# RWKV core of a three-layer kernel: the eight tiles written out on TensorE only

## Chip, cores and metric

The kernel runs on one core of one Trainium2 chip, as one program. The metric is the device time of one execution in microseconds (us), the median over several executions; lower is better. The engines are TensorE (PE; its weight loads are listed apart as PEld), VectorE (DVE), ScalarE (ACT), GpSimd (POOL) and SyncE (SP). Each has its own instruction stream, and they meet only in semaphores: an operation adds to one with `then_inc`, and `wait_ge` holds an engine until a semaphore has reached a value.

## The reference, cut to what matters

Two blocks follow one another, on x of 512 tokens by 1024 channels: a first block with an RWKV-7 layer and a latent-attention layer, each with its feed-forward network, and a second block with pooling, windowed attention and a feed-forward network. The change touches the RWKV recurrence alone, of 16 heads with 64 channels:

```python
def _rwkv7_step(S, inp):
    r, w, k, v, a, b = inp
    sa = jnp.einsum('bhvk,bhk->bhv', S, a)
    S = S * w[:, :, None, :] + sa[..., None] * b[:, :, None, :] + v[..., None] * k[:, :, None, :]
    y = jnp.einsum('bhvk,bhk->bhv', S, r)
    return S, y
```

It is run over the tokens one after the other (`lax.scan`). Behind it, y is normalised per head, a bonus term (r, k and v) is added, the sum is multiplied by a gate and then by `w_o`. The decay w, the rate a and the gate come from small two-step products (64 to 160 wide in the middle) with tanh or sigmoid.

## The kernel before

Channels lie on the 128 partitions and tokens in the free dimension, so the RWKV layer is eight tiles (DT = 8) of two heads each. The recurrence of a tile is computed in chunks of 64 tokens: the eight chunks of both heads go side by side, as 64x64 products in float32. In each chunk a triangular matrix is inverted in five levels, and then the state is carried over the chunks one after the other.

On every engine the tiles are a software pipeline. TensorE runs, for tile j, `core(j)` and then `front(j + 1, j)`. VectorE, ScalarE and GpSimd have functions of the same shape, and SyncE loads each tile's small weights.

`core(j)` on TensorE:
- for level 1 to 5 and the two heads p: the product L1555 (from GpSimd's masked `off` and VectorE's transposed `inv`), which ScalarE copies into `prod`; then L1577 (from `prod`), which VectorE adds into `inv_t` at L1075 and transposes at L1079. In level 1, L1566 stands between them; it needs all eight masks.
- between the levels, work for the next tile q = j + 1: in level 1 the key norms (L1475, from `k_sq`, which ScalarE makes at L575) and the decay product (L1479), in levels 2 and 3 the rate and gate products (L1483, L1487, L1488), in level 5 the bonus sums (L1494).
- then L1599, L1608, L1614, L1626, L1628 and L1639, and the carry of the state: for chunk 1 to 7, L1658 from the state before, VectorE's L1124, and L1662 into the output. From chunk 2 on each step waits for `state_ready`, six waits in a tile.

`front(q, last)` on TensorE: three transposes (L1501), the mean of the last tile's output (L1537), the transpose of v, and the score products L1531, with the variance of the last tile (L1541) among them. VectorE's `masks(q)` takes the scores (L1034) and seeds the inverse; behind it comes `gated_output(last)`: five operations in a row, L1053 (a reciprocal), L1055, L1057, L1061 and L1064, the last of which raises `tile_done`. Then VectorE's `core` begins with L1075 of level 1. ScalarE waits for `tile_done` ahead of `k_sq` of the next tile, in level 1.

Tiles 0 to 6 are an engine loop on TensorE, as on VectorE and ScalarE. `front(0)` ahead of the loop and `core(7, False)` behind it are written out. In this text the tiles are counted from the first to the eighth, so the loop's seven passes are tiles 1 to 7, and the `j` of the code is one less.

In the loop, a wait's value depends on the loop's register. `count` turns a value into a register, and `fixed_wait` puts a wait for the constants, long since met, ahead of the wait proper.

Of the kernel before, what the change touches and what calls it, by code (L numbers as in the profile page):

```python
# [29 lines left out]
DT = D // P  # L30
# [3 lines left out]
NCH = T // CHUNK  # L34
# [15 lines left out]
LEVELS = 5  # L50
# [142 lines left out]
def build(nc, dram, out_d):  # L193
    with ExitStack() as ctx:
# [164 lines left out]
        def fixed_wait(eng):  # L359

            eng.wait_ge(const_loaded, 32)
# [1049 lines left out]
        def _(pe):  # L1413
# [47 lines left out]
            for phase in ("r", "k", "v"):  # L1461
                q, _, src = MIXES[phase]
# [7 lines left out]
            def cols(c, n=P):  # L1470
                return slice(c * n, (c + 1) * n)
# [21 lines left out]
                pe.wait_ge(rkr_ready, q + 1)  # L1493
                pe.matmul(bank[7][:, :], const("head_ones"), rkr[:, :], start=True, stop=True).then_inc(rkrsum_ready, 1)  # L1494

            def count(value):
                return value if isinstance(value, int) else pe.to_reg(value)

            def turn(b, src):
                for c in range(TT):  # L1500
                    mm = pe.transpose(bank[b][:, cols(c)], src[:, cols(c)], const("ident"))  # L1501
                mm.then_inc(turned, 1)

            def front(q, last=None):

                for b, signal, src in ((0, adec_ready, a_dec), (1, bdec_ready, b_dec), (2, kdec_ready, k_dec)):
                    pe.wait_ge(signal, q + 1)
                    turn(b, src)
                pe.wait_ge(vs_ready, q + 1)
                pe.wait_ge(bonus_ready, q + 1)  # L1510
                if last is not None:
                    mean_of(last)
                pe.wait_ge(ggate_ready, q + 1)
                turn(3, v_s)
                fixed_wait(pe)
                pe.wait_ge(rdec_ready, q + 1)
                for p, n in SCORES:
                    left, right = ((b_dec, a_dec), (b_dec, r_dec), (k_dec, a_dec), (k_dec, r_dec))[n]
                    if (p, n) == (1, 0):
                        if last is not None:  # L1520
                            variance_of(last)
                        all_natural = count(q * 4 + 4)
                        fixed_wait(pe)
                        pe.wait_ge(natural, all_natural)
                    if last is not None and (p, n) == (0, 3):
                        fixed_wait(pe)
                        pe.wait_ge(ystd_ready, last + 1)
                    for c in range(TT):
                        for h in range(2):
                            chunk = cols(2 * c + h, CHUNK)  # L1530
                            mm = pe.matmul(bank[4 - 4 * p + n][HP[h], cols(c, CHUNK)], left[HP[p], chunk],  # L1531
                                           right[HP[p], chunk], start=True, stop=True)
                    mm.then_inc(scored, 1)

            def mean_of(j):
                pe.wait_ge(y_ready, j * 2 + 2)
                pe.matmul(bank[7][:, :], const("head_mean"), y_t[:, :], start=True, stop=True).then_inc(mean_done, 1)  # L1537

            def variance_of(j):
                pe.wait_ge(devsq_ready, j + 1)  # L1540
                pe.matmul(bank[7][:, :], const("head_mean"), y_sq[:, :], start=True, stop=True).then_inc(var_done, 1)  # L1541

            def core(j, ahead=True):
                q = j + 1
                for lv in range(1, LEVELS + 1):
                    for p in range(2):
                        b = 4 - 4 * p
                        inverse_before = count(j * 2 * LEVELS + (2 * (lv - 1) + p + 1))
                        blocks_off = count(j * 2 * LEVELS + (2 * (lv - 1) + p + 1))
                        fixed_wait(pe)  # L1550
                        pe.wait_ge(off_ready, blocks_off)
                        pe.wait_ge(inv_ready, inverse_before)
                        for c in range(TT):
                            for h in range(2):
                                mm = pe.matmul(bank[b][HP[h], cols(c, HEAD)], off[p][HP[h], c, :], inv[p][HP[h], c, :],  # L1555
                                               start=True, stop=True)
                        mm.then_inc(z_done, 1)
                    if lv == 1:

                        all_masked = count(j * 8 + 8)  # L1560
                        fixed_wait(pe)
                        pe.wait_ge(masked, all_masked)
                        for c in range(TT):
                            for p in range(2):
                                for h in range(2):
                                    mm = pe.matmul(bank[7][HP[h], cols(2 * c + p, HEAD)], ak[p][HP[h], c, :],  # L1566
                                                   v_nat[HP[h], c, HP[p]], start=True, stop=True)
                        mm.then_inc(x_done, 1)
                    for p in range(2):
                        b = 4 - 4 * p  # L1570
                        fixed_wait(pe)
                        pe.wait_ge(prod_ready, j * 2 * LEVELS + (2 * (lv - 1) + p + 1))
                        if lv > 1:
                            pe.wait_ge(invt_ready, j * 2 * LEVELS + (2 * (lv - 2) + p + 1))
                        for c in range(TT):
                            for h in range(2):
                                mm = pe.matmul(half_blocks(bank[b + 2][HP[h], cols(c, HEAD)], lv, 1),  # L1577
                                               prod[p][HP[h], c, :], half_blocks(inv_t[p][HP[h], c, :], lv, 1),
                                               start=True, stop=True)
                        mm.then_inc(grown, 1)  # L1580

                    if ahead and lv == 1:
                        pe.wait_ge(x_ready2, j + 1)
                        key_norms(q)
                        decay_product(q)
                    elif ahead and lv == 2:
                        rate_product(q)
                    elif ahead and lv == 3:
                        gate_product(q)
                    elif ahead and lv == 5:  # L1590
                        bonus_sums(q)
                fixed_wait(pe)
                pe.wait_ge(invt_ready, j * 2 * LEVELS + 2 * LEVELS)
                pe.wait_ge(x_ready2, j + 1)
                for b, src in ((4, a_nat), (5, x_nat)):
# [3 lines left out]
                                mm = pe.matmul(bank[b][HP[h], cols(2 * c + p, HEAD)], inv_t[p][HP[h], c, :],  # L1599
                                               src[HP[h], c, HP[p]], start=True, stop=True)  # L1600
                    mm.then_inc(wu_done, 1)
                fixed_wait(pe)
                pe.wait_ge(w_ready, j + 1)

                for h in range(2):
# [9 lines left out]
                                           rb[p][HP[h], c, :], start=True, stop=True)  # L1615
                mm.then_inc(rhat_done, 1)

                fixed_wait(pe)
                pe.wait_ge(u_ready, j + 1)
                if ahead:  # L1620
                    pe.wait_ge(bonus_ready, q + 1)
# [8 lines left out]
                mm.then_inc(gain_done, 1)  # L1630

                if ahead:
                    fixed_wait(pe)
                    pe.wait_ge(ggate_ready, q + 1)
                for src, scores in ((u_nat, rb), (v_nat, rk)):
                    for c in range(TT):
# [3 lines left out]
                                               scores[p][HP[h], c, :], start=(c == 0 and src is u_nat), stop=False,  # L1640
                                               skip_group_check=True)
                mm.then_inc(y_inner, 1)
                both_halves, tile_number = count(j * 2 + 2), count(j + 1)
                fixed_wait(pe)
                pe.wait_ge(tr_ready, both_halves)
                pe.wait_ge(rhat_ready, both_halves)
                pe.wait_ge(gain_ready, both_halves)
                pe.wait_ge(y_inner, tile_number)
                for ch in range(1, NCH):
                    if ch > 1:  # L1650
                        before_chunk = pe.to_reg(j * (NCH - 2) + (ch - 1)) if ahead else (NCH - 2) * j + ch - 1
                        fixed_wait(pe)
                        pe.wait_ge(state_ready, before_chunk)
                    before = gain if ch == 1 else states
                    at_ch = 0 if ch == 1 else ch
                    if ch < NCH - 1:
                        for p in range(2):
                            mm = pe.matmul(bank[ch % 2][HP[p], 0:HEAD], trans[HP[p], cols(ch, HEAD)],  # L1658
                                           before[HP[p], at_ch, :], start=True, stop=True)
                        mm.then_inc(carried, 1)  # L1660
                    for p in range(2):
                        mm = pe.matmul(bank[Y_BANKS[ch % 2]][HP[p], cols(ch // 2, CHUNK)], before[HP[p], at_ch, :],  # L1662
                                       r_hat[HP[p], cols(ch, CHUNK)], start=False, stop=(ch >= NCH - 2),
                                       skip_group_check=True)
# [5 lines left out]
            gate_product(0)  # L1670
            bonus_sums(0)
            front(0)
            with pe.Fori(0, DT - 1) as j:
                core(j)
                front(j + 1, j)
            core(DT - 1, False)
# [95 lines left out]
            with pe.Fori(0, 4) as j:  # L1772
# [22 lines left out]
                for t in range(8):  # L1795
                    p, n = t % 2, t // 2
# [155 lines left out]
```

## Time and profile before

| What | Value |
|---|---|
| three timed executions | 2703.95, 2709.41, 2716.04 us, median 2709.41 |
| profiled execution, its own time | 2716.26 us |
| its span, from the first to the last instruction | 2714.5 us |
| mean granted clock of TensorE | 0.882 of full speed |
| busy share: TensorE, its weight loads, VectorE, ScalarE, GpSimd | 90%, 68%, 51%, 37%, 2% |
| instructions | 39248 |

The RWKV core lies between about 229 and 667 us of the span. Row times are microseconds from the start of the span; the duration of a group (xN) is from its first start to its last end. "Idle before" in square brackets is the time that the engine stood idle ahead of the group, with what ended it; "issue" stands where the profile shows nothing that it waited for. PEclk is the granted clock of TensorE as a share of full speed: 1.00 is 2.4 GHz, 0.50 is 1.2 GHz.

### The profile page before, as it was taken

The numbers are of one execution on the slowest core, as the hardware profiler recorded it, in microseconds if no ns is written. First come the engines' busy times: TensorE is split into PE (matmuls) and PEld (weight loads), VectorE is DVE, ScalarE is ACT, GpSimd is POOL, SyncE is SP. The second block draws the span as 40 slices with busy tenths as digits, with TensorE's granted clock in tenths as the row PEclk, the third lists the DMA queues.
The fourth block names the chain that finished last, engine by engine and source line by source line (L and its number), as shares of the span: only waits on it lengthen the run. The fifth ranks groups of instructions, "written<-read, shape, count | busy, mean of one in ns | idle before, by whom it ended". The sixth has DMA issues, their size and how long they took to land.

```text
span 2714.5 us, 39248 instructions
## 1 busy us (share of the span) xinstructions
PE 2434.7 (90%) x14870; PEld 1838.7 (68%) x14870; DVE 1370.8 (51%) x2180; ACT 1007.8 (37%) x1581; POOL 57.1 (2%) x84
## 2 busy tenths in 40 slices
PE   5988878787799999779999899999786899999998
PEld 3866666665578888555455678888563588788886
DVE  4465565664374545564444274545535433444444
ACT  4564333431352323344344352323324443432222
POOL 0001111111000000000000000000000000000000
PEclk8996686877899999886667999999896799999999
DMA  3210000000423232110001123232120033232321
GB/s 123 94 49 7 5 6 6 6 5 2 149 76 102 93 101 81 51 32 14 15 19 51 62 78 101 93 101 81 58 74 0 22 94 106 89 100 93 98 90 60
DMA packets 53839, 168.94 MB, mean 62 GB/s; under 512 B 6992, under 2 KB 12240, under 8 KB 53584
## 3 DMA queue, kind: packets, MB, share of 16 engines
q1 hardware_dynamic: 53712, 167.08, 18.9%
q8 instruction: 99, 1.62, 0.3%
q14 instruction: 28, 0.23, 0.0%
HBM read 164.96 MB, written 2.10 MB: 62 GB/s over the span
## 4 chain that ended last, share of the span: by engine, by line
PE 79%; DVE 13%; ACT 4%; issue 3%; DMA 0%; DVEq 0%; SPq 0%; ACTq 0%
PE bank L1429 57%; PE bank L1724 2%; PE bank L1555 2%; PE bank L1448 2%; PE bank L1747 2%; PE bank L1741 2%; PE bank L1727 1%; DVE rstd L834 1%; PE bank L1789 1%; PE bank L1577 1%; PE bank L1781 1%; PE bank L1501 1%; PE bank L1599 1%; DVE x L852 1%; DVE tmp L849 1%
## 5 line engine op out<-in xcount | busy, mean ns | idle before, releaser
L1429 PE MATMUL bank<-a_hi,w_hi 128*128 128x512 f32 x1504 | 605.2, 402 | 42.2 <-DVE w_lo L828 20.6
L1429 PE MATMUL bank<-a_hi,w_lo 128*128 128x512 f32 x1504 | 590.6, 393 | 0.0
L1429 PE MATMUL bank<-a_lo,w_hi 128*128 128x512 f32 x1504 | 590.2, 392 | 0.0
L828 DVE TENSOR_TENSOR w_lo<-w_raw,w_hi 128x1024 fp32r<-128x1024 f32 (+3 forms) x336 | 371.8, 1109 | 319.1 <-ACT w_hi L458 313.1
L458 ACT ACTIVATE w_hi<-w_raw 128x1024 fp32r<-128x1024 f32 (+3 forms) x336 | 320.3, 958 | 181.6 <-PE bank L1429 179.5
L1429 PEld LDWEIGHTS bank<-a_hi,w_hi 128*128 128x128 f32 x1504 | 285.2, 190 | 123.6 <-issue 41.6
L1429 PEld LDWEIGHTS bank<-a_hi,w_lo 128*128 128x128 f32 x1504 | 285.8, 190 | 63.6 <-issue 6.5
L1429 PEld LDWEIGHTS bank<-a_lo,w_hi 128*128 128x128 f32 x1504 | 285.4, 190 | 60.1
L1429 PE MATMUL bank<-b_hi,w_hi 128*128 128x512 f32 x688 | 277.8, 404 | 18.2 <-DVE b_lo L886 18.2
L1429 PE MATMUL bank<-b_hi,w_lo 128*128 128x512 f32 x688 | 268.8, 391 | 0.0
L1429 PE MATMUL bank<-b_lo,w_hi 128*128 128x512 f32 x688 | 268.7, 390 | 0.0
L1429 PEld LDWEIGHTS bank<-b_hi,w_hi 128*128 128x128 f32 x688 | 129.5, 188 | 55.4 <-issue 20.2
L1429 PEld LDWEIGHTS bank<-b_hi,w_lo 128*128 128x128 f32 x688 | 129.6, 188 | 30.5 <-issue 4.6
L1429 PEld LDWEIGHTS bank<-b_lo,w_hi 128*128 128x128 f32 x688 | 129.6, 188 | 27.2
L1448 PE MATMUL bank<-sq,consts 128*128 128x512 f32 x186 | 103.5, 654 | 47.7 <-ACT sq L464 47.7
L1555 PEld LDWEIGHTS bank<-rw_inv,rw_off 64*64 64x64 f32 x1280 | 63.6, 194 | 68.7 <-issue 68.7
L1555 PE MATMUL bank<-rw_inv,rw_off 64*64 64x64 f32 x1280 | 71.3, 286 | 41.4 <-issue 26.6
L698 ACT ACTIVATE b_hi<-tmp 128x512 f32 (+1 forms) x66 | 41.7, 632 | 172.0 <-DVE tmp L1193 172.0
L689 ACT ACTIVATE gconv<-gpad,vecs 128x512 f32<-128x512 f32 x44 | 35.9, 817 | 184.5 <-DVE gpad L1178 184.5
L1724 PE MATMUL bank<-kf,qf 96*128 96x128 f32 (+3 forms) x128 | 78.5, 710 | 13.7 <-DVE qf L1262 13.2
L1448 PEld LDWEIGHTS bank<-sq,consts 128*128 128x128 f32 x186 | 35.7, 205 | 80.4 <-issue 50.4
L626 ACT ACTIVATE rw_prod<-bank 128x256 f32<-128x256 f32 x80 | 30.7, 383 | 141.6 <-PE bank L1555 140.8
(284 smaller groups left out, 3136.9 us busy)
## 6 DMA issues: line engine op xcount, KB each, us to landing
w_raw<-in_f0gu SPq DMA_DIRECT2D x44, 512.0 KB, 3.3
w_raw<-in_f1gu SPq DMA_DIRECT2D x44, 512.0 KB, 3.3
w_raw<-in_f2gu SPq DMA_DIRECT2D x44, 512.0 KB, 3.3
w_raw<-in_f0dn SPq DMA_DIRECT2D x16, 512.0 KB, 3.3
w_raw<-in_f1dn SPq DMA_DIRECT2D x16, 512.0 KB, 3.3
w_raw<-in_mix SPq DMA_DIRECT2D x16, 512.0 KB, 3.3
w_raw<-in_f2dn SPq DMA_DIRECT2D x16, 512.0 KB, 3.3
w_raw<-in_in SPq DMA_DIRECT2D x10, 512.0 KB, 3.3
```

What stands on the lines that cost most here:

```text
L458: act.activation(w_hi[r][:, 0:n, :], raw[r][:, 0:n, :], ACT.Copy).then_inc(w_high[r], 1)
L626: act.activation(prod[p][:, :, :], bank[4 - 4 * p][:, 0:TT * HEAD].rearrange("p (c n) -> p c n", c=TT), ACT.Copy).then_inc(prod_ready, 1)
L689: act.activation(gconv[:, :], gpad[:, 2:T + 2], ACT.Identity, scale=column(vecs, base + 2, 4 * ft), bias=column(vecs, base + 3, 4 * ft))\
L698: act.activation(tile(opnd["b"][0], 2 * i + r // 2), tmp[(r // 2) % 2][:, :], ACT.Copy)\
L828: dve.tensor_tensor(w_lo[r][:, 0:n, :], raw[r][:, 0:n, :], w_hi[r][:, 0:n, :].bitcast(F32), ALU.subtract).then_inc(w_split[r], 1)
L834: dve.reciprocal(rstd[:, :], std[:, :]).then_inc(rstd_ready, 1)
L1429: mm = pe.matmul(bank[r][:, :], w[r][:, k, :], a[:, k, :], start=(k == 0 and n == 0), stop=(k == kt - 1 and n == 2))
L1448: mm = pe.matmul(bank[7][:, :], const("ones"), sq[(first + j) % 2][:, :], start=(j == 0), stop=(j == n - 1))
L1555: mm = pe.matmul(bank[b][HP[h], cols(c, HEAD)], off[p][HP[h], c, :], inv[p][HP[h], c, :], start=True, stop=True)
L1724: pe.matmul(bank[4 + p][:, 0:n], qf[p][0:QK, cols(b)], kf[p][0:QK, 0:n], start=True, stop=False, skip_group_check=True)
L1741: mm = pe.transpose(bank[6][:, cols(c)], prob[t % 4][:, cols(c)], const("ident"))
L1747: mm = pe.matmul(bank[7][HP[p], c * P:T], v_tok[p][:, c, :], prob_t[p][:, c, c * P:T], start=(c == 0), stop=(c == TT - 1), skip_group_chec ...
```

## The change

On TensorE the loop over the seven tiles becomes a Python loop, so that the code of each is written out, one after the other. The numbers of tiles in the wait values are then constants; `count` and the register forms fall away, and with them all twelve `fixed_wait` lines of `front` and `core`. What is computed, the order of the matmuls and the semaphores are the same. VectorE, ScalarE, GpSimd and SyncE are untouched and keep their loops.

```diff
@@ front
                 turn(3, v_s)
-                fixed_wait(pe)
                 pe.wait_ge(rdec_ready, q + 1)
...
-                        all_natural = count(q * 4 + 4)
-                        fixed_wait(pe)
-                        pe.wait_ge(natural, all_natural)
+                        pe.wait_ge(natural, q * 4 + 4)
                     if last is not None and (p, n) == (0, 3):
-                        fixed_wait(pe)
                         pe.wait_ge(ystd_ready, last + 1)
@@ core
-                        inverse_before = count(j * 2 * LEVELS + (2 * (lv - 1) + p + 1))
-                        blocks_off = count(j * 2 * LEVELS + (2 * (lv - 1) + p + 1))
-                        fixed_wait(pe)
-                        pe.wait_ge(off_ready, blocks_off)
+                        inverse_before = j * 2 * LEVELS + (2 * (lv - 1) + p + 1)
+                        pe.wait_ge(off_ready, j * 2 * LEVELS + (2 * (lv - 1) + p + 1))
                         pe.wait_ge(inv_ready, inverse_before)
...
-                        all_masked = count(j * 8 + 8)
-                        fixed_wait(pe)
-                        pe.wait_ge(masked, all_masked)
+                        pe.wait_ge(masked, j * 8 + 8)
...
-                        fixed_wait(pe)
                         pe.wait_ge(prod_ready, j * 2 * LEVELS + (2 * (lv - 1) + p + 1))
...
-                fixed_wait(pe)
                 pe.wait_ge(invt_ready, j * 2 * LEVELS + 2 * LEVELS)
                 pe.wait_ge(x_ready2, j + 1)
...
-                fixed_wait(pe)
                 pe.wait_ge(w_ready, j + 1)
...
-                fixed_wait(pe)
                 pe.wait_ge(u_ready, j + 1)
                 if ahead:
                     pe.wait_ge(bonus_ready, q + 1)
...
                 if ahead:
-                    fixed_wait(pe)
                     pe.wait_ge(ggate_ready, q + 1)
...
-                both_halves, tile_number = count(j * 2 + 2), count(j + 1)
-                fixed_wait(pe)
-                pe.wait_ge(tr_ready, both_halves)
-                pe.wait_ge(rhat_ready, both_halves)
-                pe.wait_ge(gain_ready, both_halves)
-                pe.wait_ge(y_inner, tile_number)
+                pe.wait_ge(tr_ready, j * 2 + 2)
+                pe.wait_ge(rhat_ready, j * 2 + 2)
+                pe.wait_ge(gain_ready, j * 2 + 2)
+                pe.wait_ge(y_inner, j + 1)
                 for ch in range(1, NCH):
                     if ch > 1:
-                        before_chunk = pe.to_reg(j * (NCH - 2) + (ch - 1)) if ahead else (NCH - 2) * j + ch - 1
-                        fixed_wait(pe)
-                        pe.wait_ge(state_ready, before_chunk)
+                        pe.wait_ge(state_ready, j * (NCH - 2) + (ch - 1))
@@ the tiles
             front(0)
-            with pe.Fori(0, DT - 1) as j:
+            for j in range(DT - 1):
                 core(j)
                 front(j + 1, j)
             core(DT - 1, False)
```

## Rows read from the trace of the kernel before

**Rows 1.** Who waited for whom, 229 to 627 us: total us, times, longest us.

```profile
PE bank L1555 <- issue: 26.6, 6, 4.7
```

**Rows 2.** Timeline of all engines, turn into the second tile: start, duration, engine, line.

```profile
286.15 0.93 PE L1531 MATMUL bank<-rw_r_dec,rw_k_dec 64*64 64x64 f32 x32
...
288.23 0.74 DVE L1034 TENSOR_TENSOR rw_rk<-bank,consts 128x256 f32<-128x256 f32 x2
...
291.80 1.97 PE L1555 MATMUL bank<-rw_inv,rw_off 64*64 64x64 f32 x32 [4.71 <-issue]
...
295.17 0.69 DVE L1064 TENSOR_TENSOR z_t<-rw_k_inv,v_t 128x512 f32 x1
295.24 1.92 PE L1577 MATMUL bank<-rw_inv_t,rw_prod 64*64 64x32 f32 x32
...
297.08 2.07 PE L1475 MATMUL bank<-rw_k_sq,consts 128*128 128x512 f32 x2
```

**Rows 3.** The same timeline, turn into the third tile.

```profile
349.43 0.74 DVE L1034 TENSOR_TENSOR rw_rk<-bank,consts 128x256 f32<-128x256 f32 x2
...
352.43 1.97 PE L1555 MATMUL bank<-rw_inv,rw_off 64*64 64x64 f32 x32 [4.15 <-issue]
...
355.82 1.09 PE L1577 MATMUL bank<-rw_inv_t,rw_prod 64*64 64x32 f32 x32
...
356.11 0.69 DVE L1064 TENSOR_TENSOR z_t<-rw_k_inv,v_t 128x512 f32 x1
...
357.78 1.12 PE L1475 MATMUL bank<-rw_k_sq,consts 128*128 128x512 f32 x2 [0.87 <-ACT rw_k_sq L575]
```

**Rows 4.** The same timeline, turn into the eighth tile, which is written out.

```profile
626.94 0.86 PE L1531 MATMUL bank<-rw_r_dec,rw_k_dec 64*64 64x64 f32 x29
...
627.70 0.63 PE L1555 MATMUL bank<-rw_inv,rw_off 64*64 64x64 f32 x15
...
629.01 0.74 DVE L1034 TENSOR_TENSOR rw_rk<-bank,consts 128x256 f32<-128x256 f32 x2
...
629.90 1.15 PE L1566 MATMUL bank<-rw_v_nat,rw_ak 64*64 64x64 f32 x32 [0.62 <-DVE rw_rk L1034]
...
635.47 0.69 DVE L1064 TENSOR_TENSOR z_t<-rw_k_inv,v_t 128x512 f32 x1
...
636.99 1.97 PE L1555 MATMUL bank<-rw_inv,rw_off 64*64 64x64 f32 x32 [5.03 <-DVE rw_inv L1079]
```

**Rows 5.** Stretches from L1475 to L1494, tiles 1 to 7; last: levels 2 to 5, tile 8.

```profile
core 0: us, PE busy (x), PEclk, DMA share, GB/s
236.44:263.74 27.30, 24.79 (x269) 0.50 0.03 8
297.08:324.30 27.22, 24.71 (x268) 0.50 0.03 8
357.78:379.44 21.66, 18.08 (x267) 0.77 0.04 11
413.03:440.30 27.27, 24.76 (x269) 0.50 0.03 8
473.99:495.70 21.71, 18.13 (x266) 0.76 0.04 11
528.72:548.27 19.55, 14.96 (x266) 0.96 0.04 12
582.48:603.49 21.01, 17.44 (x266) 0.79 0.01 2
636.99:652.22 15.23, 14.50 (x256) 0.50 0.01 2
```

**Rows 6.** The chain that ended last, third tile: a single wait, then a state step.

```profile
357.01 0.73 ACT rw_k_sq L575
357.74 0.04 issue
357.78 1.12 PE bank L1475 x2
...
389.29 0.29 DVE rw_states L1124
389.58 0.14 issue
389.72 0.35 PE bank L1658 x4
```

More of the change, by code:

```diff
@@ L1494, in bonus_sums @@
                 pe.matmul(bank[7][:, :], const("head_ones"), rkr[:, :], start=True, stop=True).then_inc(rkrsum_ready, 1)
-            def count(value):
-                return value if isinstance(value, int) else pe.to_reg(value)
             def turn(b, src):
```

## The prediction

> **What bounds the kernel now.** I read the list of waits of the RWKV core first, then the timeline around the turn from one tile to the next, then the granted clock by stretch, and last the chain of work that ended last for the short waits inside a tile.
>
> The waits name what the change aims at: before the first triangular product of a tile (L1555) TensorE stands idle for "issue", that is for nothing that the profile can name, 6 times, 26.6 us in all, 4.7 us at most [rows 1]. The loop runs seven times, so it jumps back six times: this is the jump. The second tile shows one: the last score products end at 287.08 us and L1555 starts at 291.80 us, though all that it needs is there [rows 2]. The entry to the eighth tile is the counter-example and the key to this prediction. It lies behind the loop's end, is already written out, and L1555 starts there at once, the moment the scores end [rows 4].
>
> The reader should now ask who else is late at the turn. VectorE masks the scores (L1034, start and duration added) until 288.97, 350.17 and 629.75 us in the three turns shown, and then works off five operations of the tile just finished (`gated_output`, L1053 to L1064), the last of which ends at 295.86, 356.80 and 636.16 us [rows 2 to 4]. Only then can VectorE take the first growth step of the new tile, and only then, because ScalarE waits for `tile_done`, is the squared key made on which TensorE's L1475 waits. So at a turn the VectorE tail, 6.4 to 6.9 us, is longer than the stall, 4.0 to 4.7 us, and runs beside it. The eighth tile proves it: without a stall TensorE does L1555, L1566 and L1577 early and then stands idle for 5.03 us for VectorE [rows 4]. The stall is mostly not removed by the change; it is moved behind L1577.
>
> **What the place of the idle time does to the clock.** TensorE's granted clock is at one of two levels, 1.2 or 2.4 GHz (0.50 or 1.00 in the rows). Ahead of each turn it is at 2.4, and after each idle time of over 4 us it is at 1.2: L1555 takes 1.97 us behind the stall in the second and third tiles and behind the 5.03 us in the eighth [rows 2 to 4]. What differs is how long it stays low. In the third tile L1577 is already at 2.4 GHz (1.09 us) and L1475 too (1.12 us); in the second they take 1.92 and 2.07 us [rows 2, 3]. By stretch, from L1475 to the bonus sums at L1494: tiles 1, 2 and 4 run the whole stretch at 0.50 and take 27.30, 27.22 and 27.27 us, tiles 3, 5, 6 and 7 run at 0.76 to 0.96 and take 21.66, 21.71, 19.55 and 21.01 us [rows 5]. The means are 27.26 and 20.98: **a tile that comes to L1475 with the low clock costs 6.28 us more.** No tile that was low at L1475 recovered before L1494: three of three, and the eighth, which has no L1475 but alternates L1555 and L1577, stayed at 0.50 to the end of them [rows 5]. The four that recovered did so while L1555 and L1566 ran, ahead of L1475.
>
> After the change L1555 and L1566 run before the idle time, at the high clock, and the idle time lies directly ahead of L1475. What lifted the clock in four tiles now comes before the fall. Both written-out turns say what follows: tile 1, entered from straight code, and tile 8 were low for the stretch behind [rows 5].
>
> **The change part by part**, against the profiled execution's own 2716.26 us (span 2714.5 and 1.8 around it; the median of the three timed runs is 2709.41, 6.85 lower).
>
> *The stall*: 6 jumps removed, 26.6 us nominally [rows 1]. Of it arrives what the path behind gains. From the end of the masks to L1475 it is 8.11 us in the second tile (low clock, L1577 is late as well) and 7.61 us in the third [rows 2, 3]. Without a stall, VectorE's tail takes 6.41 us [rows 4], and from L1064's end to L1475 it is 0.98 us where ScalarE sets it [rows 3], together 7.39 us. So 0.72 us for each of the two low tiles and 0.22 us for each of the four others: **-2.3 us**. The other 24 us are hidden by VectorE's tail; if that cover were gone they would be the gain.
>
> *The clock*: all six tiles behind a removed jump come to L1475 low, two did already, four are new: 4 x 6.28 = **+25.1 us**. Bounds: 0 (the mix stays) and -2 x 6.28 = -12.6 (none is low).
>
> *The waits*: the `fixed_wait` lines and the register counts go. Where two or more waits stood, `fixed_wait` was one of them; where now one wait stands, the matmul may carry it itself. The chain shows both sorts: from ScalarE's squared key to L1475, one wait, 0.04 us; from VectorE's new state to L1658, `fixed_wait` and one other, 0.14 us [rows 6]. The state carry waits six times a tile in sequence with nothing else to do: 6 x 8 x 0.10 = **-4.8 us**. Bounds: 0 if the 0.14 belongs to VectorE's signal and not to the wait's form, and -4.8. I take the full value, since both rows end in a TensorE matmul of this loop. L1555, L1577 above level 1, L1599 and L1626 keep two waits, so nothing there; L1566, L1608 and the score products become single, but TensorE or VectorE is busy with other work when they come, so 0.
>
> *Added*: TensorE's program is seven tiles longer, fetched in order. The turn into tile 8 and the code behind it show no gap from fetching [rows 4], so 0; the bound on the other side is stalls like the old ones, 6 x 4.7 us, in places where nothing hides them. The semaphore values are the same, and the three engines that keep loops still wait on the same signals; SyncE's tile loads wait for `lora_done` and `bonus_ready` and are a tile ahead, so they move with the rest.
>
> Sum: 2716.26 - 2.3 + 25.1 - 4.8 = 2734.3 us. The three timed runs lie about 6 us apart, one tile's price. If that is a tile more or fewer in the low state, the changed kernel, in which all are low, gives 2734 whatever the run; if it lies elsewhere in the program, the same sum on the median gives 2727.4. I take the middle, **2731 us**, slower by 0.8%.
>
> **The rivals.** A change under about 0.5% (13.5 us, 2696 to 2723) can't be told from none here.
>
> *The mix of clocks stays.* Two tiles of six low, as now: 2716.3 - 7.1 = 2709 us, or 2702 on the median. For it: when the clock came back differed from tile to tile for the same work. Against: the four recoveries needed L1555 and L1566 behind the idle time. With three to five low tiles the time is 2715 to 2728. Chance of two or three low tiles: 0.2.
>
> *The clock recovers everywhere, faster.* The place is L1475 to L1555 of level 2: if these lift the clock, all six tiles run as the four did: 2716.3 - 7.1 - 12.6 = 2697 us, 2690 on the median. It decides from the point where at most one tile of six stays low. Against it stand the three low stretches of 27.2 to 27.3 us at 0.50. Chance 0.08.
>
> *The jump is what the tile waits for, faster.* The 26.6 us go and the state waits with them: 2716.3 - 26.6 - 4.8 = 2685 us. It needs VectorE's tail to shrink with the stall, and tile 8 shows it does not. Chance 0.06. Beside it a rule: the Trainium skill, in "Runtime: NRT & Kernel Launch", section "Instruction fetch mechanics", says that a taken branch out of the fetched window stalls until its target is fetched, and that kernels prefer full unrolling for this. By that rule the change is worth those 2685 us; the trace agrees on the stall itself, 26.6 us at six jumps, and not on who waits for it.
>
> *Fetching straight code stalls.* Slower still: six gaps of 4.7 us on the path, 2734 + 28 = 2762 us. The fall into tiles 1 and 8 speaks against. Chance 0.04.
>
> The forecast, at least four tiles of six low, has 0.62. Slower: 0.62 + 0.04 = 0.66; same: 0.2; faster: 0.08 + 0.06 = 0.14. The range reaches from the mix on the median, 2702, to the forecast with a tile and a little more on top, 2742; the likeliest case's own range is 2721 to 2740.
>
> **What would show it.** Right: no "issue" idle time ahead of L1555 at the turns; L1475 preceded by about 5 us of idle ended by ScalarE; all stretches from L1475 to L1494 near 27.3 us at 0.50; 0.04 us in place of 0.14 in the state steps, their period 0.70 and not 0.80. Wrong: stretches of 21 us with a clock of 0.8 behind the moved idle time, or L1064 ending earlier than 6.4 us behind the masks.

## The result, and the profile after

The changed kernel takes 2729.07 us (median of 14 executions) against 2709.71 us before: ratio 1.0073, interval 1.0056 to 1.0089. It is slower by 0.7%, where 2731 us and +0.8% were forecast. The profiled execution took 2733.60 us, span 2731.8 us; the forecast's sum for it had been 2734.3. One of the 14 executions, 3489.62 us at a mean granted clock of 0.625, was a slow one and is left out of the ratio; without it the median is 2729.06 us.

In the new listing L1555 is L1546, L1566 is L1555, L1577 is L1565, L1531 is L1524, L1658 is L1638 and L1662 is L1642; L1475 and L1494 kept their numbers, and so did all lines of the other engines.

The list of waits in the same stretch as [rows 1], total us, times and longest us:

```profile
PE bank L1475 <- ACT rw_k_sq L575: 32.3, 6, 5.4
ACT rw_k_sq L575 <- DVE z_t L1064: 28.6, 6, 4.8
...
PE bank L1546 <- DVE rw_inv L1043: 1.9, 7, 0.3
```

No row "PE bank L1546 <- issue" is left: the six stalls, 26.6 us, are gone. In their place stand six waits of TensorE for ScalarE's squared key, 32.3 us, and ScalarE in turn waits for VectorE's L1064. The timeline of the turn into the second tile, to be read beside [rows 2] and [rows 4]:

```profile
286.39 0.86 PE L1524 MATMUL bank<-rw_r_dec,rw_k_dec 64*64 64x64 f32 x29
...
287.15 0.63 PE L1546 MATMUL bank<-rw_inv,rw_off 64*64 64x64 f32 x15
...
288.47 0.74 DVE L1034 TENSOR_TENSOR rw_rk<-bank,consts 128x256 f32<-128x256 f32 x2
...
289.26 1.15 PE L1555 MATMUL bank<-rw_v_nat,rw_ak 64*64 64x64 f32 x32 [0.53 <-DVE rw_rk L1034]
290.24 1.07 PE L1565 MATMUL bank<-rw_inv_t,rw_prod 64*64 64x32 f32 x32
...
294.94 0.69 DVE L1064 TENSOR_TENSOR z_t<-rw_k_inv,v_t 128x512 f32 x1
...
295.84 0.72 ACT L575 ACTIVATE rw_k_sq<-k_t,tvec 128x512 f32 x1 [4.79 <-DVE z_t L1064]
...
296.71 2.04 PE L1475 MATMUL bank<-rw_k_sq,consts 128*128 128x512 f32 x2 [5.39 <-ACT rw_k_sq L575]
```

Level 1 now runs at the high clock (L1565 1.07 us) directly behind the scores, is done at 291.31 us, and then TensorE waits for VectorE's tail, which ends at 295.63 us, 6.42 us behind the masks. L1475 then takes 2.04 us: the clock has fallen in the idle time. The granted clock from L1475 to L1494, tiles 1 to 7 (columns as in [rows 5]):

```profile
237.56:264.79 27.23, 24.71 (x269) 0.50 0.03 8
296.71:323.90 27.19, 24.68 (x267) 0.50 0.03 8
357.13:384.31 27.18, 24.67 (x266) 0.50 0.03 8
416.21:443.40 27.19, 24.68 (x267) 0.50 0.03 8
476.61:503.80 27.19, 24.68 (x267) 0.50 0.03 8
535.70:562.88 27.18, 24.68 (x266) 0.50 0.03 8
596.08:623.26 27.18, 24.67 (x266) 0.50 0.01 1
```

Where [rows 5] had three low stretches and four at 0.76 to 0.96, all seven are at 0.50. Tiles 2 to 7 together took 138.42 us before and take 163.11 us now: +24.7 us.

The chain that ended last, two state steps of the second tile, beside [rows 6]:

```profile
334.14 0.29 DVE rw_states L1124
334.43 0.04 issue
334.48 0.36 PE bank L1638 x4
334.83 0.03 issue
334.86 0.29 DVE rw_states L1124
335.15 0.04 issue
335.19 0.36 PE bank L1638 x4
```

From VectorE's state to the product it is 0.04 us now, and a step takes 0.72 us in place of 0.80.

### The profile page after: what moved, and what is told of

Same layout as the page of the kernel before. It is cut to its first block, busy times and chain, and to the rows that moved or that the text cites. A ratio compares the mean times of both kernels' runs of the same rounds, so it can differ in the third digit from the quotient of the medians.

```text
span 2731.8 us, 38975 instructions
## 1 busy us (share of the span) xinstructions
PE 2450.1 (90%) x14870; PEld 1840.7 (67%) x14870; DVE 1368.4 (50%) x2180; ACT 1006.0 (37%) x1581; POOL 55.2 (2%) x84
## 4 chain that ended last, share of the span: by engine, by line
PE 79%; DVE 13%; ACT 4%; issue 3%; DVEq 0%; DMA 0%; SPq 0%; ACTq 0%
PE bank L1429 57%; PE bank L1704 2%; PE bank L1448 2%; PE bank L1546 2%; PE bank L1727 2%; PE bank L1721 1%; PE bank L1707 1%; DVE rstd L834 1%; PE bank L1769 1%; PE bank L1586 1%; PE bank L1761 1%; DVE rw_k_clamp L1053 1%; PE bank L1565 1%; PE bank L1783 1%; PE bank L1498 1%
## 5 line engine op out<-in xcount | busy, mean ns | idle before, releaser
L1429 PEld LDWEIGHTS bank<-b_lo,w_hi 128*128 128x128 f32 x688 | 129.7, 189 | 27.2
L1546 PEld LDWEIGHTS bank<-rw_inv,rw_off 64*64 64x64 f32 x1280 | 67.7, 203 | 50.2 <-issue 48.4
L1546 PE MATMUL bank<-rw_inv,rw_off 64*64 64x64 f32 x1280 | 76.5, 297 | 15.5 <-DVE rw_inv L1079 10.9
L1075 DVE TENSOR_TENSOR rw_inv_t<-bank,rw_inv_t 128x128 f32<-128x128 f32 x80 | 22.5, 281 | 117.2 <-PE bank L1565 116.3
```

Source lines behind the costliest of these rows:

```text
L1429: mm = pe.matmul(bank[r][:, :], w[r][:, k, :], a[:, k, :], start=(k == 0 and n == 0), stop=(k == kt - 1 and n == 2))
```

## The experiments

All were timed beside the kernel before, in 4 to 10 executions each; where microseconds of profiled executions are compared, it is said. Theory A is the prediction's: the place of the idle time sets the clock of the tile.

**Work in the idle time.** The repeated product writes a bank that nobody reads before it is overwritten.

```diff
                         mm.then_inc(grown, 1)
+                    if lv == 1 and j:
+                        for _ in range(5):
+                            for c in range(TT):
+                                for p in range(2):
+                                    for h in range(2):
+                                        pe.matmul(bank[1][HP[h], cols(2 * c + p, HEAD)], ak[p][HP[h], c, :],
+                                                  v_nat[HP[h], c, HP[p]], start=True, stop=True)
```

> The changed kernel with work put in the moved idle time: behind level 1 of each tile but the first, TensorE repeats the product v_nat by ak five times (80 matmuls, about 5 us at the high clock) into a bank that nobody reads; the results are the same. Theory A (the place of the idle time sets the clock): TensorE comes to L1475 at 1.00, the stretches from L1475 to L1494 take about 21 us in place of 27.2, so 6 x 6.28 = 38 us less than the changed kernel: 2696 us against its 2733.6 in the profile, below the kernel before. Theory B (the longer straight program costs time by its fetching): the program is longer still, so 2734 us or more, stretches unchanged at 0.50. Theory C (the low clock is chance, tied to no place): stretches of both sorts, 2700 to 2734.

Measured: 2687.97 us, ratio 0.9898 (0.9851 to 0.9944) to the kernel before; 2688.47 us in the profile, 45 us less than the changed kernel. One turn, then all six stretches from L1475 to L1494:

```profile
450.66 4.86 PE L1575 MATMUL bank<-rw_v_nat,rw_ak 64*64 64x64 f32 x160
456.20 1.10 PE L1475 MATMUL bank<-rw_k_sq,consts 128*128 128x512 f32 x2 [0.69 <-ACT rw_k_sq L575]
```

```profile
293.00:315.75 22.75, 19.94 (x267) 0.67 0.04 11
347.55:370.25 22.70, 19.93 (x267) 0.67 0.04 10
402.11:423.99 21.88, 18.31 (x267) 0.75 0.04 10
456.20:477.67 21.47, 17.89 (x266) 0.77 0.04 11
510.55:531.75 21.20, 17.63 (x266) 0.78 0.04 12
564.79:585.63 20.84, 17.26 (x266) 0.80 0.01 2
```

L1475 runs high in all six tiles (1.10 us), and the six stretches take 130.8 us, 32 of the 45 us less than in the changed kernel. Two things that the expectation had not counted add to it: the eighth tile, which is filled too, takes 4.8 us less from its masks to L1064, and tile 1, which is not filled, came high to L1475 and takes 2.9 us less to L1494. The program is longer still and the time falls, so theory B, that straight code costs by its fetching, is out; theory C, chance, would have left some of the six tiles low at L1475, and none was. 4.9 us of useless matmuls a tile make the kernel faster than both.

**Written out, with the waits of before.** Only the Python loop and constant values; each `fixed_wait` stays.

```diff
-                        before_chunk = pe.to_reg(j * (NCH - 2) + (ch - 1)) if ahead else (NCH - 2) * j + ch - 1
+                        before_chunk = (NCH - 2) * j + ch - 1
...
-            with pe.Fori(0, DT - 1) as j:
+            for j in range(DT - 1):
                 core(j)
                 front(j + 1, j)
```

> TensorE's tiles written out as in the changed kernel, but every fixed_wait line left in. Theory A: the clock doesn't depend on them, so all stretches from L1475 to L1494 stay at 27.2 us and 0.50, and only the state steps get their 0.10 us back, 6 x 8 x 0.10 = 4.8 us more than the changed kernel: 2738 us, with 0.14 and not 0.04 ahead of the state products. Theory D (the waits' form is what slowed the kernel): back to the kernel before, 2709 us.

Measured: 2739.05 us, ratio 1.0089 (1.0058 to 1.0120). So the waits' form is not what slowed the kernel. By the medians this run is 10 us above the changed kernel, twice the 4.8 expected, though the intervals of the two to the kernel before overlap. The chain that ended last, second tile:

```profile
327.52 0.85 issue
328.38 0.35 PE bank L1658 x4
328.72 0.02 issue
328.75 0.29 DVE rw_states L1124
329.04 0.14 issue
329.18 0.35 PE bank L1658 x4
```

The 0.14 us are back in each step, a step takes 0.80 us again. The 0.85 us ahead of the first step, where `fixed_wait` and four other waits stand, is in this tile alone: the other seven have 0.14 there, as has the changed kernel in all eight. So it is 0.7 us once and not the price of five waits; its cause stays open. More lies in the clock behind the carry of the state. From the first to the last transpose L1501 (L1498 in the changed kernel) the seven tiles take 31.3 us here, at 0.62 to 0.65, and 24.8 us in the changed kernel, where four of the seven run at 1.00 and take 2.8 us each; why they are all low here was not tested. In the profiles tile 1, which came high here (20.80 us at 0.80 against 27.23), makes up for these 6.4 us. The stretches of tiles 2 to 7 are 27.2 us, as expected.

**A loop, with its jump in the idle time.** Only level 1 of tile 1 is written out, ahead of the loop; the loop stays, and the stall is moved.

```diff
+            levels(0, 1, 1)
             with pe.Fori(0, DT - 1) as j:
                 core(j)
                 front(j + 1, j)
+                levels(j + 1, 1, 1)
```

`levels(j, 1, 1)` is level 1 of tile j, taken out of `core`, which now begins with L1475. The waits keep their form, their values counted into registers.

> The kernel before, with its loop on TensorE and its fixed_wait lines, but the loop's turn put behind level 1: the first level of tile 1 stands ahead of the loop, and each pass begins with L1475 and ends with the first level of the next tile. So the jump and its fetch fall into the time in which TensorE would wait for VectorE, and nothing is written out. Theory A: no stall ahead of level 1, the idle time lies directly ahead of L1475, the clock is low there in all six tiles, stretches 27.2 us; the time is that of the written-out form with fixed_wait, 2738 us. Theory B (straight code is what costs): a loop of the same length as before, so 2709 to 2716 us.

Measured: 2736.33 us, ratio 1.0079 (1.0053 to 1.0104). A loop with six jumps and its old waits loses as much as the written-out form with its old waits (2739.05 us). Its turn into the second tile and its six stretches:

```profile
291.51 1.10 PE L1579 MATMUL bank<-rw_inv_t,rw_prod 64*64 64x32 f32 x32
296.15 0.69 DVE L1064 TENSOR_TENSOR z_t<-rw_k_inv,v_t 128x512 f32 x1
...
297.82 2.07 PE L1475 MATMUL bank<-rw_k_sq,consts 128*128 128x512 f32 x2 [5.21 <-ACT rw_k_sq L575]
```

```profile
297.82:325.04 27.22, 24.71 (x267) 0.50 0.02 7
358.74:385.94 27.20, 24.70 (x266) 0.50 0.03 7
419.89:447.10 27.21, 24.70 (x267) 0.50 0.03 7
479.41:503.66 24.25, 21.21 (x266) 0.64 0.03 8
536.67:563.88 27.21, 24.71 (x267) 0.50 0.02 7
597.62:624.83 27.21, 24.70 (x266) 0.50 0.00 0
```

The jump is inside the 5.2 us and costs nothing there: from the masks to L1475 it is 7.41 us in the second tile, against 7.50 in the changed kernel, which has no jump. Five stretches are low throughout; the fourth recovered part of the way, the only one of all the runs that was low at L1475 and did.

**The squared key without waiting for VectorE's tail**, on the changed kernel.

```diff
-                            if not isinstance(j, int):
-                                act.wait_ge(tile_done, j)
                             prep_inputs(j + 1)
```

> The changed kernel, but ScalarE doesn't wait for tile_done ahead of the squared key of the next tile (the buffers that it writes were last read by work that ScalarE has already waited for). Theory A: L1475 and L1479 run directly behind level 1 at the high clock, inside the idle time, so the low stretch begins with L1546 of level 2: it loses their 4.0 us, six times 4.2 us or 25 us less than the changed kernel, 2708 us; if the idle time that is left (about 3 us) no longer lowers the clock, 2696 to 2700. Theory B: only the 2.1 us of the two products at the high clock are hidden, 13 us less, 2721 us.

Measured: 2699.66 us, ratio 0.9948 (0.9925 to 0.9972), 29 us below the changed kernel by the medians, where 25 were expected. The time alone would also fit the other case of the expectation, 2696 to 2700 us with the clock no longer lowered; the rows decide against it. Its listing has the lines two lower (L1473 is L1475, L1544 is L1546):

```profile
284.06 1.10 PE L1473 MATMUL bank<-rw_k_sq,consts 128*128 128x512 f32 x2 [0.49 <-ACT rw_k_sq L575]
285.08 1.12 PE L1477 MATMUL bank<-lora_wa,lora 64*128 64x512 f32 x2
288.71 1.50 PE L1544 MATMUL bank<-rw_inv,rw_off 64*64 64x64 f32 x32 [2.50 <-DVE rw_inv L1077]
```

Both products run high inside the idle time; 2.50 us of it are left, and the clock falls behind them (0.52 from L1544 to the bonus sums); the stretches from L1473 to L1492 are alike in all six tiles, 27.2 to 27.4 us at 0.60 to 0.62. What is gained lies ahead of them: from the masks to the key norms it is 2.60 us in place of 7.50, six times 4.9 us, or 29.

**The same edit on the kernel before**, with its loop.

> The kernel before, with its loop and its fixed_wait lines, and only ScalarE's wait for tile_done taken away. Theory A: the stall at the jump (4.0 to 4.7 us) still holds level 1 back until L1064 is nearly done, so L1475 comes 0 to 1 us earlier a tile: 2704 to 2711 us, and what writing out is worth on this footing (changed kernel with the early key: 2699.7 us) is 5 to 11 us. Rival: the early key alone is worth its 32 us in the loop as well: about 2680 us.

Measured: 2704.17 us, ratio 0.9990 (0.9969 to 1.0011). One turn (lines two lower than before):

```profile
290.43 1.97 PE L1553 MATMUL bank<-rw_inv,rw_off 64*64 64x64 f32 x32 [4.02 <-issue]
...
294.24 0.69 DVE L1062 TENSOR_TENSOR z_t<-rw_k_inv,v_t 128x512 f32 x1
...
295.40 1.13 PE L1473 MATMUL bank<-rw_k_sq,consts 128*128 128x512 f32 x2 [0.17 <-ACT rw_k_sq L575]
```

The stall is there and level 1 ends only when the tail does, so the early key has next to nothing to win, although the key norms come high in all six tiles. On this footing writing out is worth 4.5 us by the medians, just under the 5 to 11 expected, and the two intervals overlap by a little, so that much is not shown.

**Every wait of a tile filled**, on the changed kernel: the first experiment, and the product once more ahead of L1483, ahead of L1487 and in level 5 between the heads.

```diff
+                        if lv == 5 and p == 1:
+                            warm(1)
...
                     elif ahead and lv == 2:
+                        warm(1)
                         rate_product(q)
                     elif ahead and lv == 3:
+                        warm(1)
                         gate_product(q)
```

> The changed kernel with the same repeated product in the idle time behind level 1 (five times) and once more (16 matmuls, about 1 us) in each of the three shorter waits of a tile: ahead of L1483, ahead of L1487 and in level 5 between the two heads. Theory A: with the first filling alone the clock comes high to L1475 and falls later, at L1487 (stretches 20.8 to 22.8 us at 0.67 to 0.80); with the waits filled too it stays high, stretches near 19.6 us as the best tile of the kernel before had, so about 2 us less for each of six tiles, 2676 us in the profile. Rival: each filling delays what waits behind it, and the clock falls anyway: 3 x 7 x up to 1 us more, 2688 to 2709 us.

Measured: 2670.64 us, ratio 0.9865 (0.9836 to 0.9894). That is 17 us below the first experiment; the profiled execution took 2668.22 us, where 2676 were expected. One of its stretches; all seven take 19.02 us at 1.00:

```profile
288.23:307.25 19.02, 17.29 (x362) 1.00 0.04 13
```

**Early key and filled waits**: the two together, with the product twice behind L1479 in place of the five times, and five times in the eighth tile.

> The changed kernel with both: ScalarE's squared key doesn't wait for tile_done, and the repeated product stands behind L1479 (twice, 2 us of the 2.5 us that are left idle there), once in each of the three shorter waits, and five times in the eighth tile's idle time. Theory A: the low stretch that the early key still had (22.7 us at 0.52 from L1546 of level 2 to L1494) runs high, 6 us less a tile, six tiles: 2694.6 - 36 = 2659 us in the profile. Rival: the early key and the filling give the same microseconds, so no more than the better of the two, 2688 us.

Measured: 2645.12 us, ratio 0.9767 (0.9740 to 0.9793), 65 us faster than before (2710.42 us beside it) and 84 us than the changed kernel by the medians; the fastest of all. One of its stretches, which now holds VectorE's tail as well:

```profile
282.02:303.79 21.77, 19.57 (x427) 1.00 0.04 11
```

The stretch from the early key took 27.37 us at 0.60 without filling and 21.77 us at 1.00 with it, and the gain adds to that of the early key: alone the two save 58 and 29 us against the changed kernel, together 84. The rival, that both give the same microseconds, is out.

## Why the prediction was right

*The stall is hidden by VectorE's tail.* Right: the stalls, 26.6 us, are gone and six waits of 5.4 us have come. The turn from the masks to L1475 is 7.50 us in the second tile, where 7.39 was forecast: the tail 6.42 as in tile 8 (6.41), and ScalarE's part 1.08 in place of 0.98. Over the six turns it was 46.76 us before and is 44.91 us now, so the gain was 1.9 us and not 2.3.

*The clock.* Right in size and in place from L1475 to L1494: +24.7 us against +25.1. That the place is the cause is shown from both sides: a loop with the jump moved into the same place loses as much, and work put there takes the loss away. The step "no tile that was low at L1475 recovered before L1494" is too strong as a law: one stretch of the loop with the moved jump did, at 24.25 us. The prediction also says that L1555 and L1566 are what lifted the clock in four tiles. No run separates these products from others, so that part stays argued. And it has no term for the clock behind L1494, which moved as well: from the first to the last transpose L1501 seven tiles took 29.6 us before and take 24.8 now, as four of them run high.

*Tile 1 as a witness* was weaker than it was made. It came low in the changed kernel, as forecast, but high to L1475 in six of the seven other runs (its stretch took 20.80 us in the one with `fixed_wait` kept). Ahead of its L1475 there is no idle time of 5 us, so it says little about the tiles that have one; tile 8 and the recoveries carry the argument.

*The waits.* Right in kind, a little too large: 0.04 in place of 0.14 us, but from the product's start to VectorE's next state it takes about 0.02 us longer, so a step gains 0.08 and 48 steps 3.8 us, not 4.8.

*The sum*, with the measured sizes: 2716.26 - 1.9 + 24.7 - 3.8 = 2735.3 us, against 2733.60 in the profile. What the sum lacks are the transposes, -4.8 us, 1.2 us more ahead of the first masks and 1.8 us more behind L1064 of the eighth tile, which bring it to 2733.5; other pieces, of up to 2 us, cancel. So the terms left out happen to cancel too.

*The spread.* The median, 2729, lies between the two readings that the forecast could not choose between, 2734 and 2727.4, and taking their middle was no reading of the trace: that it came within 2 us is partly luck. The reading that gives 2734 "whatever the run" is not borne out: the changed kernel's executions spread from 2721.09 to 2734.33 us, and the profiled one is among its longest. The first 14 executions of the kernel before, 2701.78 to 2724.15 us, lie in four groups some 7 us apart, which would fit one tile more or fewer in the low state, but the 22 timed beside the first experiments fill the range from 2700.38 to 2725.89 us without such gaps. Their mean granted clock is 0.891 in the shortest and 0.877 in the longest, in the changed kernel 0.881 and 0.873, so the clock goes with the time; which stretches are low in which execution stays a conjecture without a profile of each.

*The rule on branches.* At six jumps TensorE stood idle for 26.6 us, and at the same place in straight code it does not. The Trainium skill, "Runtime: NRT & Kernel Launch", section "Instruction fetch mechanics", has a taken branch whose target is not in the fetched window stall until it is fetched. The trace agrees on the stall, though no row names fetching as its cause. Straight code is not free of unnamed gaps, as the prediction read it: in the eighth tile of the kernel before the chain has 0.62 us ahead of L1658; the changed kernel has none of that length on TensorE. The rule was no guide to the time, since another engine was late by more.

## What to carry to other kernels

Before a stall is removed, look for who is late behind it, and then for what the engine does between the stall's old place and its new one: here an idle time of 4.0 to 4.8 us ahead of the first product of level 1 was followed by a high clock at the key norms in ten turns of twelve (the kernel before, and its form with the early key), and one of 5.2 to 5.4 us directly ahead of L1475 by a low one there in all 18 turns of three kernels, at about 6 us a tile in all but one. Length alone is not the reason: the two turns of the twelve that stayed low have stalls of 4.71 and 4.64 us, but one with 4.78 us came high, and behind the 2.50 us left with the early key in the changed kernel the clock was low in all six tiles. What work lifts it no run separates. On TensorE count an idle gap by what runs low behind it and not by its length. A useless product in a gap that can't be closed can pay: it took 41 us off the changed kernel. An earlier signal to the engine that waits pays as well once the stall is gone, and the two add.

## What the runs showed of the hardware

- TensorE stayed at the low clock for 27.2 us in which it was busy for 24.7 [rows 5, and all stretches after]. The Trainium skill, "TensorE: Matmul & The Clock Gate", section "Loop structure matters more than you think", says that the loop nest determines whether matmuls stay warm, and sets matmuls back to back against a loop that waits long for DMA ahead of each. The runs agree, though the waits here are for ScalarE and VectorE: 27.2 us with TensorE idle in them, 19.0 us for the same products with the waits filled.
- A jump back of this loop leaves TensorE idle for 4.0 to 4.8 us, and costs nothing when it falls into a wait that is there anyway (5.2 us in the loop with the moved jump).
- From the release to the start of the matmul behind it the chain shows 0.04 us where one wait stands, 0.14 us where `fixed_wait` and another stand, and also 0.14 us where four stand. Where `fixed_wait` and four stand with constant values it was 0.14 us in seven tiles and 0.85 us in one of the run with `fixed_wait` kept, and 0.62 us in the eighth tile of the kernel before, so the number of waits alone does not set it.
